# Softmax attention on one core: where the reciprocals of the row sums are multiplied in

## The chip, the cores and the metric

The kernel runs on one core of a Trainium2 chip. The metric is the time of one execution in microseconds (us), as the median of the runs shown. The engines are TensorE (PE, and PEld for its weight loads), VectorE (DVE), ScalarE (ACT), GpSimd (POOL) and SyncE (SP, which issues transfers here).

## The reference, cut to what matters

The program is one inference step of two layers for 512 prompt tokens and 64 sample tokens, width 1024, all in 32-bit floats. A layer has a gated feed-forward block (1024 to 2816 and back), one input projection into three groups of heads, their mixing, an output projection, a second feed-forward block and a gated embedding. The parts that the change touches are the two attentions:

```
# sliding window, 6 query heads, with a sink in the sum; latent attention, 6 heads
s = scores(q, k) * scale (+ bias, mask)
m = max(s);  e = exp(s - m);  p = e / sum(e)      # the sliding window adds exp(sink - m) to the sum
out = p @ v
```

## The kernel before, in words

Matrix products with weights run as three products of split numbers (high and low parts) in the helper `dense`, whose matmuls are line 1493; they are the feed-forward blocks and the projections. Between the input projections and the output projection of each layer lies the attention: 30 units (UNITS), five (v = 0 to 4) for each of six pairs of heads. Pairs 0 to 2 are the sliding window (units 0 to 14), pairs 3 to 5 the latent attention (units 15 to 29). A unit is a block of 128 queries of both heads of a pair, or, for v = 4, the 64 sample queries of both heads stacked on the 128 partitions. The keys of a unit are 128, 256, 256, 256 and 192 in the sliding window and 128, 256, 384, 512 and 576 in the latent attention, for each head.

A unit u goes through these steps. In the text they have the letters that stand ahead of them:

- S: TensorE computes the scores (`scores`, lines 1755 to 1763).
- B: in the sliding window VectorE adds distances and writes the scores to SBUF (`bias`, 1270 and 1272).
- M: VectorE takes the row maximum (`bound`, TENSOR_REDUCE of line 1287) and multiplies it by the negative scale (TENSOR_SCALAR of line 1289, two columns, or one for v = 4).
- E: ScalarE takes the exponential into `prob`, one instruction for each head, with the row sums (`softmax_exp`, 745 to 755).
- I: VectorE inverts the sums (`invert`, 1298).
- D: GpSimd multiplies the 128 x 128 identity by each head's reciprocals (`scale_identity`, 1435), into `scaled_id`.
- T: TensorE multiplies every 128-key tile of `prob` by that scaled identity, which turns the tile and divides it at once (`turn`, 1780 and 1783), into two PSUM banks that all units share.
- C: ScalarE copies the turned tiles to SBUF (`copy_t`, 766 to 770).
- W: TensorE multiplies them with the values (`weigh`, 1809).

The orders are written out by hand, and every engine works through its own list: TensorE S(u+3), T(u+1), W(u); ScalarE C(u+1), E(u+3), and after every fifth unit the copies of the outputs (`outputs`, 777 and 779); VectorE B(u+3), I(u+2), M(u+3), then its part of the outputs (`hid_lo`, 1304) and, in some units, the norm of the recurrent heads (`head_norm`, 1225 to 1236); GpSimd D(u). `prob`, `stat` and `scaled_id` have two buffers, used by even and odd units. E(u+3) waits for T(u+1), which reads the same buffer of `prob`. Ahead of each latent pair `project` (1718 to 1737) makes its queries, keys and values. A real transpose by TensorE already occurs in `turn_blocks` (1582).

Of the kernel before, what the change touches and what calls it, by code (L numbers as in the profile page):

```python
# [26 lines left out]
ALU = mybir.AluOpType  # L27
# [3 lines left out]
P = 128  # L31
# [171 lines left out]
def hybrid_step(nc, x_t, p_t, w_all, uq, ukv, par_d, logits_d, cos_sin, ident_d, ones_d, head_ones_d, comb_d,  # L203
# [3 lines left out]
    with ctx:  # L207
# [67 lines left out]
        def arena(i):  # L275

            m = Arena()
            xg_at, hid_at = region[i], region[1 - i]
            hid_lo_at = hid_at + KD * T_BYTES
            m.xg_hi = place(f"xg_hi_{i}", [P, KD, TOK], F32R, at=xg_at)  # L280
            m.xg_lo = place(f"xg_lo_{i}", [P, KD, TOK], F32R, at=xg_at + KD * T_BYTES)
            m.hid_hi = place(f"hid_hi_{i}", [P, KD, TOK], F32R, at=hid_at)
            m.hid_lo = place(f"hid_lo_{i}", [P, KD, TOK], F32R, at=hid_lo_at)
            m.out_raw = place(f"out_raw_{i}", [P, KD, TOK], at=hid_lo_at)
            m.tmp = place(f"tmp_{i}", [P, 2, TOK], at=hid_lo_at + 6 * T_BYTES)
            m.tq = place(f"tq_{i}", [P, TOK], at=hid_at + 2 * T_BYTES)
            m.cq1_sq = place(f"cq1_sq_{i}", [P, TOK], at=hid_at)
            m.kr = place(f"kr_{i}", [P, TOK], at=hid_at + T_BYTES)
            m.c_root = place(f"c_root_{i}", [P, TOK], at=hid_at + 2 * T_BYTES)
            m.A = place(f"A_{i}", [P, 2, N_HG, 64], at=hid_at + 3 * T_BYTES)  # L290
            m.swvT = place(f"swvT_{i}", [P, TOK], at=hid_at + 5 * T_BYTES)
            m.eG = place(f"eG_{i}", [P, 2, TOK], at=hid_at + 6 * T_BYTES)
            m.lv_q = m.eG
            m.qG = place(f"qG_{i}", [P, 2, TOK], at=hid_lo_at)
            m.fx = place(f"fx_{i}", [P, 2, TOK], at=hid_lo_at + 2 * T_BYTES)
            m.lv_e = place(f"lv_e_{i}", [P, 2, TOK], at=hid_lo_at + 2 * T_BYTES)
            m.vT = place(f"vT_{i}", [P, 2, TOK], at=hid_lo_at + 4 * T_BYTES)
            m.kdT = place(f"kdT_{i}", [P, 2, N_HG, 64], at=hid_lo_at + 4 * T_BYTES)
            m.kd = place(f"kd_{i}", [P, 2, TOK], at=hid_lo_at + 6 * T_BYTES)
            m.lv_k = m.kd  # L300
            m.y = place(f"y_{i}", [P, KD, TOK], at=hid_at)
            off = [xg_at]

            def over(name, shape):
                t = place(name, shape, at=off[0])
                off[0] += -(-int(np.prod(shape[1:])) * 4 // 32) * 32
                assert off[0] <= xg_at + 2 * KD * T_BYTES
                return t

            m.kT = over(f"kT_{i}", [P, 2, PROMPT + PAST + SAMPLE])  # L310
            m.qT = over(f"qT_{i}", [P, 2, TOK])
            m.prob = over(f"prob_{i}", [P, 2, 2, 512])
            m.probT = over(f"probT_{i}", [P, 2, 2, 512])
            m.scaled_id = over(f"scaled_id_{i}", [P, 2, 2, P])
            m.stat = over(f"stat_{i}", [P, 2, 8])
            m.ukv_w = over(f"ukv_w_{i}", [P, 3, 256])
            return m
# [43 lines left out]
        def ev(name, per, seed=0):  # L361
            return Event(ctx, nc, name, per, seed)
# [6 lines left out]
        silu_done = ev("silu_done", 44)  # L369
        prod_done = ev("prod_done", 44)  # L370
        hidhi_ready = ev("hidhi_ready", 44)
        hid_ready = ev("hid_ready", 44)
        xhi_ready = ev("xhi_ready", 32, 8)
        xg_ready = ev("xg_ready", 32, 8)
        sq_done = ev("sq_done", 28)
# [59 lines left out]
        bound_done = ev("bound_done", UNITS)  # L435
        exp_done = ev("exp_done", UNITS // 2)
        recip_done = ev("recip_done", UNITS)
        id_ready = ev("id_ready", UNITS)
        turned = ev("turned", UNITS)
        probT_ready = ev("probT_ready", UNITS)  # L440
        pv_done = ev("pv_done", UNITS)
# [416 lines left out]
        def _(dve):  # L858
# [81 lines left out]
            def ffn(L, f):  # L940
                roots = 1 if f == "ffn1" else 5
                for g, pairs in enumerate(FF_GROUPS):
# [3 lines left out]
                    def two_pairs(i, c, u, tile, first):  # L946
                        for pr in range(2):
                            step(L, c + 2 * pr, i)
                            if first and pr == 0:
                                step(L, c + 1, i)  # L950
                                inverse(L, f"{f}.norm", roots, r[:, :], 1 if f == "ffn1" else 3)

                            ug = u + 2 * pr + (1 if first and pr else 0)
                            scaled(L, ug, halves(gate[:, pr, :]), i).then_inc(drained.sem, 1)
                            if not (first and pr == 0):
                                step(L, c + 2 * pr + 1, i)
                            scaled(L, ug + 1, halves(val[:, pr, :]), i) \
                                .then_inc(drained.sem, 2 if first and pr == 0 else 1)
                            j = j0 + tile + pr
                            dve.wait_ge(drained.sem, drained.at(L, ug + 2, i * 4))  # L960
                            dve.wait_ge(silu_done.sem, silu_done.at(L, j + 1, i * 2))
                            dve.tensor_tensor(val[:, pr, :], gate[:, pr, :], val[:, pr, :], ALU.mult) \  # L962
                               .then_inc(prod_done.sem, 1)
                            dve.wait_ge(hidhi_ready.sem, hidhi_ready.at(L, j + 1, i * 2))
                            dve.tensor_tensor(m.hid_lo[:, tile + pr + i * 2, :], val[:, pr, :],  # L965
                                              m.hid_hi[:, tile + pr + i * 2, :].bitcast(F32), ALU.subtract) \
                               .then_inc(hid_ready.sem, 1)

                    if g == 0:
                        two_pairs(0, c0, u0, 0, True)  # L970
# [321 lines left out]
            def invert(L, u):  # L1292

                b, n = u % 2, 1 if unit(u)[2] == 4 else 2
                exp_wait(dve, L, u)
                if u >= 2:
                    dve.wait_ge(id_ready.sem, id_ready.at(L, u - 1))
                dve.reciprocal(m.stat[:, b, 6:6 + n], m.stat[:, b, 4:4 + n]).then_inc(recip_done.sem, 1)

            def outputs(L, pair, part):  # L1300
# [102 lines left out]
        def _(pool):  # L1403
# [17 lines left out]
                        pool.wait_ge(made.sem, made.at(L, US[norm] + 1))  # L1421
                    square(t, sq_done.at(L, 7 * set_no + t), acc_done.at(L, 8 * set_no + t))

            def scale_identity(L, u):

                b, n = u % 2, 1 if unit(u)[2] == 4 else 2
                if u == 0:
                    pool.wait_ge(k_placed.sem, k_placed.at(L, 2))
                else:
                    pool.wait_ge(id_ready.sem, id_ready.at(L, u))  # L1430
                if u >= 2:

                    pool.wait_ge(turned.sem, turned.at(L, u - 1))
                pool.wait_ge(recip_done.sem, recip_done.at(L, u + 1))
                pool.tensor_tensor(m.scaled_id[:, b, 0:n, :], ident[:, :].unsqueeze(1).to_broadcast([P, n, P]),  # L1435
                                   m.stat[:, b, 6:6 + n].unsqueeze(2).to_broadcast([P, n, P]), ALU.mult) \
                    .then_inc(id_ready.sem, 1)

            for L, m in enumerate(arenas):
                squares(L, 0, lambda t: pool.wait_ge(drained.sem, drained.at(L, US[f"ffn1.2.down{t}"] + 1)),  # L1440
# [14 lines left out]
                                     krs[64:96, lo:hi].unsqueeze(1).to_broadcast([32, 2, hi - lo])) \  # L1455
                        .then_inc(k_placed.sem, 1)
                for u in range(UNITS):
                    scale_identity(L, u)
                squares(L, 1, lambda t: pool.wait_ge(drained.sem, drained.at(L, US[f"out{t}"] + 1)), "cq.norm")
                squares(L, 2, lambda t: pool.wait_ge(drained.sem, drained.at(L, US[f"ffn2.2.down{t}"] + 1)),  # L1460
                        "ffn2.norm")
# [5 lines left out]
        def _(pe):  # L1467
# [46 lines left out]
            def ffn(L, f):  # L1514
                set_no = 0 if f == "ffn1" else 2
                for g, pairs in enumerate(FF_GROUPS):
# [20 lines left out]
                    with pe.Fori(0, KD // 4) as i:  # L1537
                        for q in range(4):
                            ready(L, d0 + q, v0 + q, i)
                            wait = (lambda k: pe.wait_ge(hid_ready.sem, hid_ready.at(L, j0 + k + 1))) \  # L1540
                                if q == 0 else None
                            dense(d0 + q, v0 + q, m.hid_hi, m.hid_lo, tuple(range(pairs)), wait=wait) \
                                .then_inc(made.sem, 1)
# [223 lines left out]
            def turn(L, u):  # L1767

                v, tiles = unit(u)[2], unit_tiles(u)
                pe.wait_ge(id_ready.sem, id_ready.at(L, u + 1))  # L1770
                if u:
                    pe.wait_ge(probT_ready.sem, probT_ready.at(L, u))
                by_itself(pe)
                flat = m.prob[:, u % 2, :, :].rearrange("p a n -> p (a n)")
                for i in range(len(tiles)):
                    if v == 4:
                        last = i == len(tiles) - 1
                        kn = 64 if last else P
                        to = ps[0:64, 7, 0:P] if last else ps[:, 6, P * i:P * i + P]
                        ins = pe.matmul(to, flat[:, P * i:P * i + kn], m.scaled_id[:, u % 2, 0, :], start=True, stop=True)  # L1780
                        continue
                    for a in range(2):
                        ins = pe.matmul(ps[:, 6 + a, P * i:P * i + P], m.prob[:, u % 2, a, P * i:P * i + P],  # L1783
                                        m.scaled_id[:, u % 2, a, :], start=True, stop=True)
                ins.then_inc(turned.sem, 1)

            def weigh(L, u):
# [245 lines left out]
```

## Time and profile before

| what | value |
|---|---|
| median of three runs | 2464.92 us (2464.24 to 2465.0) |
| span of the profiled execution, first to last instruction | 2462.1 us |
| median less span | 2.8 us |
| attention of layer 0, first scaled identity to first product of the output projection | 576.5 to 688.65 us |
| attention of layer 1, the same | 1793.1 to 1905.0 us |
| scaled identities | 60 on GpSimd |
| mean granted TensorE clock | 0.997 |

The span is that of one execution under the profiler. What lies around it (2.8 us) is taken as unchanged. Times in rows are microseconds from the start of that span, means of groups are nanoseconds.

### The profile page before, as it was taken

The page shows a single profiled execution, that of the slowest core. Times are in us where ns is not written, and L with a number is a line of the kernel's source. Part 1 is how long each engine was busy: PE and PEld are TensorE (multiplying, and loading weights), DVE is VectorE, ACT ScalarE, POOL GpSimd, SP SyncE. Part 2 cuts the span into 40 slices and gives each one's busy share as a digit, 9 for nine tenths or more (in the row PEclk, how much of TensorE's full clock was granted, in tenths as well). Part 3 has the DMA queues.
Part 4 walks back from the last instruction along what each step waited for, and adds up shares of the span by engine and source line. Part 5 has one row for each costly group of instructions (what it writes and reads, how often), then busy time and mean ns, then how long its engine had stood idle before and what let it go on. Part 6 is the DMA issues. An engine that isn't in the chain of part 4 may idle for free. (4 is left out here: it accounts for less than half of the span.)

```text
span 2462.1 us, 46461 instructions
## 1 busy us (share of the span) xinstructions
PE 2408.9 (98%) x19198; PEld 2341.7 (95%) x19198; DVE 1230.9 (50%) x1710; ACT 766.4 (31%) x1131; POOL 269.3 (11%) x194
## 2 busy tenths in 40 slices
PE   8999999998999999999999999999989999999997
PEld 8999999997799999999999999999967999999997
DVE  6434334787545434345754343457865453343456
ACT  4212223435533222223332121233465232221231
POOL 0000003101140000004300000040010400000043
PEclk9999999999999999999999999999999999999998
DMA  4322223211022222223223222232110222222231
GB/s 158 109 84 85 85 77 94 85 61 50 1 61 87 85 78 85 80 83 94 87 77 116 77 85 86 77 103 78 58 36 1 86 77 86 77 85 85 78 94 65
DMA packets 60284, 194.28 MB, mean 79 GB/s; under 512 B 9137, under 2 KB 13489, under 8 KB 60153
## 3 DMA queue, kind: packets, MB, share of 16 engines
q1 hardware_dynamic: 58864, 190.12, 25.1%
q10 hardware_dynamic: 1296, 2.38, 0.3%
q8 instruction: 94, 1.54, 0.3%
q14 instruction: 30, 0.24, 0.0%
HBM read 188.59 MB, written 3.88 MB: 78 GB/s over the span
## 5 line engine op out<-in xcount | busy, mean ns | idle before, releaser
L1493 PE MATMUL ps<-xg_hi,w_hi 128*128 128x288 f32 x3616 | 778.9, 297 | 12.5 <-DVE w_lo L870 11.1
L1493 PE MATMUL ps<-xg_lo,w_hi 128*128 128x288 f32 x3616 | 774.9, 296 | 0.0
L1493 PE MATMUL ps<-xg_hi,w_lo 128*128 128x288 f32 x3616 | 774.7, 296 | 0.0
L1493 PEld LDWEIGHTS ps<-xg_hi,w_hi 128*128 128x128 f32 x3616 | 583.1, 189 | 15.0 <-DVE w_lo L870 11.1
L1493 PEld LDWEIGHTS ps<-xg_lo,w_hi 128*128 128x128 f32 x3616 | 583.3, 189 | 0.0
L1493 PEld LDWEIGHTS ps<-xg_hi,w_lo 128*128 128x128 f32 x3616 | 583.0, 189 | 0.0
L870 DVE TENSOR_TENSOR w_lo<-w_raw,w_hi 128x1024 fp32r<-128x1024 f32 x344 | 427.6, 1244 | 235.4 <-ACT w_hi L576 229.8
L576 ACT ACTIVATE w_hi<-w_raw 128x1024 fp32r<-128x1024 f32 x344 | 360.4, 1049 | 388.6 <-PE ps L1493 388.0
L1493 PE MATMUL ps<-hid_hi,w_hi 128*128 128x288 f32 x1664 | 356.5, 296 | 0.0
L1493 PE MATMUL ps<-hid_lo,w_hi 128*128 128x288 f32 x1664 | 356.4, 296 | 0.0
L1493 PE MATMUL ps<-hid_hi,w_lo 128*128 128x288 f32 x1664 | 356.2, 296 | 0.0
L1493 PEld LDWEIGHTS ps<-hid_hi,w_hi 128*128 128x128 f32 x1664 | 268.1, 189 | 0.1
L1493 PEld LDWEIGHTS ps<-hid_hi,w_lo 128*128 128x128 f32 x1664 | 268.1, 189 | 0.0
L1493 PEld LDWEIGHTS ps<-hid_lo,w_hi 128*128 128x128 f32 x1664 | 268.1, 189 | 0.0
L981 DVE SCALAR_TENSOR_TENSOR h<-ps,h 128x576 f32 (+1 forms) x96 | 72.8, 758 | 279.0 <-PE ps L1493 278.5
L627 ACT ACTIVATE hid_hi<-val 128x576 f32 (+1 forms) x88 | 60.4, 686 | 475.9 <-DVE val L962 475.9
L1409 POOL TENSOR_TENSOR acc<-h 128x576 f32<-128x576 f32 x8 | 11.0, 1376 | 1620.9 <-DVE h L981 1561.1
L893 DVE TENSOR_TENSOR val<-ps,r 128x576 f32<-128x576 f32 x88 | 66.6, 757 | 217.3 <-PE ps L1493 217.3
L893 DVE TENSOR_TENSOR gate<-ps,r 128x576 f32<-128x576 f32 x103 | 78.0, 757 | 177.8 <-PE ps L1493 177.5
L623 ACT ACTIVATE gate<-gate 128x576 f32<-128x576 f32 x88 | 60.5, 687 | 339.5 <-DVE gate L893 339.5
L1414 POOL TENSOR_TENSOR acc<-acc,sq 128x576 f32<-128x576 f32 x55 | 120.0, 2183 | 4.3
L965 DVE TENSOR_TENSOR hid_lo<-val,hid_hi 128x576 f32 (+1 forms) x88 | 66.8, 759 | 84.9 <-ACT hid_hi L627 84.9
(223 smaller groups left out, 1597.2 us busy)
## 6 DMA issues: line engine op xcount, KB each, us to landing
w_raw<-w_all SPq DMA_DIRECT2D x344, 512.0 KB, 3.6
h<-x_t ACTq DMA_DIRECT2D x8, 288.0 KB, 7.6
y_t<-y SPq DMA_DIRECT2D x16, 144.0 KB, 1.9
uq_w<-uq SPq DMA_DIRECT2D x2, 768.0 KB, 5.3
p_raw<-p_t SPq DMA_DIRECT2D x2, 576.0 KB, 6.5
ukv_w<-ukv SPq DMA_DIRECT2D x2, 384.0 KB
ckv<-ckv_c SPq DMA_DIRECT2D x2, 256.0 KB, 5.3
ckv_o<-ckv SPq DMA_DIRECT2D x2, 256.0 KB, 3.8
```

Of the source, the lines that this page charges most:

```text
L576: act.activation(w_hi[:, s, :], w_raw[:, n % RAW_SLOTS, :], ACT.Copy).then_inc(whi_ready.sem, 1)
L623: act.activation(gate[:, pr, :], gate[:, pr, :], ACT.Silu).then_inc(silu_done.sem, 1)
L627: act.activation(m.hid_hi[:, tile + pr + i * 2, :], val[:, pr, :], ACT.Copy) \
L870: dve.tensor_tensor(w_lo[:, s, :], w_raw[:, n % RAW_SLOTS, :], w_hi[:, s, :].bitcast(F32), ALU.subtract).then_inc(wlo_ready.sem, 1)
L893: return dve.tensor_tensor(out, slot(u), halves(r[:, :]), ALU.mult)
L965: dve.tensor_tensor(m.hid_lo[:, tile + pr + i * 2, :], val[:, pr, :], m.hid_hi[:, tile + pr + i * 2, :].bitcast(F32), ALU.subtract) \
L981: dve.scalar_tensor_tensor(halves(h[:, t, :]), slot(v0 + q), 0.5, halves(h[:, t, :]), ALU.mult, ALU.add).then_inc(drained.sem, 1)
L1409: pool.tensor_tensor(acc[:, :], h[:, 0, :], h[:, 0, :], ALU.mult).then_inc(acc_done.sem, 1)
L1414: pool.tensor_tensor(acc[:, :], acc[:, :], sq[:, :], ALU.add).then_inc(acc_done.sem, 1)
L1493: ins = pe.matmul(ps[:, bank(u) + c, 0:HALF], w, m[:, k, c * HALF:(c + 1) * HALF], start=(k == kts[0] and i == 0), stop=(k == kts[-1] and ...
```

## The change

`scaled_id` goes away. GpSimd multiplies the probabilities themselves, in place in `prob`, by the reciprocals (`divide` in place of `scale_identity`), and `turn` uses TensorE's transpose with the plain identity in place of a matmul with the scaled one. The event that GpSimd signals is renamed (`weights_ready`); the renaming of `hid_ready` moves nothing.

```diff
-            m.scaled_id = over(f"scaled_id_{i}", [P, 2, 2, P])
...
-                    dve.wait_ge(id_ready.sem, id_ready.at(L, u - 1))
+                    dve.wait_ge(weights_ready.sem, weights_ready.at(L, u - 1))
...
-            def scale_identity(L, u):
-
-                b, n = u % 2, 1 if unit(u)[2] == 4 else 2
+            def divide(L, u):
+
+                b, n, nk = u % 2, 1 if unit(u)[2] == 4 else 2, unit_keys(u)
                 if u == 0:
                     pool.wait_ge(k_placed.sem, k_placed.at(L, 2))
-                else:
-                    pool.wait_ge(id_ready.sem, id_ready.at(L, u))
-                if u >= 2:
-
-                    pool.wait_ge(turned.sem, turned.at(L, u - 1))
                 pool.wait_ge(recip_done.sem, recip_done.at(L, u + 1))
-                pool.tensor_tensor(m.scaled_id[:, b, 0:n, :], ident[:, :].unsqueeze(1).to_broadcast([P, n, P]),
-                                   m.stat[:, b, 6:6 + n].unsqueeze(2).to_broadcast([P, n, P]), ALU.mult) \
-                    .then_inc(id_ready.sem, 1)
+                flat = m.prob[:, b, :, :].rearrange("p a n -> p (a n)")
+                prob = flat[:, 0:nk].unsqueeze(1) if n == 1 else m.prob[:, b, :, 0:nk]
+                pool.tensor_tensor(prob, prob, m.stat[:, b, 6:6 + n].unsqueeze(2).to_broadcast([P, n, nk]),
+                                   ALU.mult).then_inc(weights_ready.sem, 1)
...
-                pe.wait_ge(id_ready.sem, id_ready.at(L, u + 1))
+                pe.wait_ge(weights_ready.sem, weights_ready.at(L, u + 1))
...
-                        ins = pe.matmul(to, flat[:, P * i:P * i + kn], m.scaled_id[:, u % 2, 0, :], start=True, stop=True)
+                        ins = pe.transpose(to, flat[:, P * i:P * i + kn], ident[:, :])
...
-                        ins = pe.matmul(ps[:, 6 + a, P * i:P * i + P], m.prob[:, u % 2, a, P * i:P * i + P],
-                                        m.scaled_id[:, u % 2, a, :], start=True, stop=True)
+                        ins = pe.transpose(ps[:, 6 + a, P * i:P * i + P], m.prob[:, u % 2, a, P * i:P * i + P],
+                                           ident[:, :])
```

## Rows read from the trace of the kernel before

**Rows 1.** Stretches: length; busy PE, PEld, DVE, ACT, POOL; clock; DMA share, GB/s.
```profile
572.00:608.00 36.00, 29.99 (x306) 21.60 (x305) 26.66 (x98) 24.26 (x82) 8.50 (x16) 1.00 0.18 49
635.00:660.00 25.00, 24.21 (x177) 18.59 (x176) 17.38 (x26) 14.63 (x35) 2.85 (x5) 1.00 0.01 2
2445.00:2450.00 5.00, 2.65 (x7) 0.92 (x5) 4.69 (x9) 2.76 (x5) 0.00 (x0) 0.86 0.00 0
```

**Rows 2.** The list of waits: total us, times, longest.
```profile
PE ps L1783 <- POOL scaled_id L1435: 8.0, 12, 1.3
```

**Rows 3.** The turns and the transposes by tile and line: count, ns min/median/max.
```profile
L1783 PE MATMUL ps<-scaled_id,prob x408: 269/275/377, 577.3 to 1900.2; 128*128 128x128 f32 x136
...
L1780 PE MATMUL ps<-scaled_id,prob x84: 272/275/377, 586.4 to 1902.8; 128*128 128x128 f32 x60, 128*64 128x128 f32 x24
...
L1582 PE MATMUL ps<-ident,vT x20: 272/273/303, 482.4 to 1700.0; 128*128 128x128 f32 x16, 128*64 128x128 f32 x4
```

**Rows 4.** Timeline of TensorE: ten transposes, a turn, and what follows each.
```profile
482.42 1.29 PE L1582 MATMUL ps<-ident,vT 128*128 128x128 f32 x10 [0.28 <-DVE vT L893]
483.46 0.51 PE L1493 MATMUL ps<-xg_hi,w_hi 128*128 128x288 f32 x2
...
621.37 0.61 PE L1783 MATMUL ps<-scaled_id,prob 128*128 128x128 f32 x4
621.91 0.60 PE L1809 MATMUL ps<-probT,swv 128*64 128x64 f32 x8
```

**Rows 5.** GpSimd: two groups of its lines, one row of its timeline.
```profile
L1435 POOL TENSOR_TENSOR scaled_id<-ident,stat 128x256 f32<-128x256 f32 x48 | 29.4, 612 | 109.0 <-DVE stat L1298 107.5 <-PE ps L1783 1.5
L1449 POOL TENSOR_TENSOR sq<-cq 128x576 f32<-128x576 f32 x2 | 2.3, 1147 | 15.5 <-DVE cq L893 15.5
...
2442.68 1.43 POOL L1414 TENSOR_TENSOR acc<-acc,sq 128x576 f32<-128x576 f32 x1
```

**Rows 6.** Timeline of one round of the sliding window, units 6 and 7.
```profile
588.34 0.51 ACT L745 ACTIVATE prob<-score,stat 128x257 f32<-128x257 f32 x1 [0.58 <-DVE stat L1289]
...
589.46 0.17 DVE L1298 RECIPROCAL stat<-stat 128x2 f32<-128x2 f32 x1 [0.24 <-ACT prob L745]
...
589.80 0.61 POOL L1435 TENSOR_TENSOR scaled_id<-ident,stat 128x256 f32<-128x256 f32 x1 [1.57 <-DVE stat L1298]
590.25 0.19 DVE L1289 TENSOR_SCALAR stat<-stat 128x2 f32<-128x2 f32 x1
...
590.47 0.51 ACT L745 ACTIVATE prob<-score,stat 128x257 f32<-128x257 f32 x1 [0.77 <-DVE stat L1289]
```

**Rows 7.** Timeline: GpSimd beside small VectorE instructions, overlapped and alone.
```profile
584.86 0.40 POOL L1435 TENSOR_TENSOR scaled_id<-ident,stat 128x128 f32<-128x128 f32 x1 [1.36 <-DVE stat L1298]
585.04 0.24 DVE L1289 TENSOR_SCALAR stat<-stat 128x2 f32<-128x2 f32 x1
...
588.13 0.17 DVE L1289 TENSOR_SCALAR stat<-stat 128x2 f32<-128x2 f32 x1
...
594.67 0.61 POOL L1435 TENSOR_TENSOR scaled_id<-ident,stat 128x256 f32<-128x256 f32 x1 [2.12 <-DVE stat L1298]
...
594.85 0.51 DVE L1304 TENSOR_TENSOR hid_lo<-out_raw,hid_hi 128x64 fp32r<-128x64 f32 x1
...
606.12 0.22 DVE L1304 TENSOR_TENSOR hid_lo<-out_raw,hid_hi 128x64 fp32r<-128x64 f32 x1
```

**Rows 8.** Timeline of the widest latent units, 18, 23 and 28.
```profile
627.74 0.61 POOL L1435 TENSOR_TENSOR scaled_id<-ident,stat 128x256 f32<-128x256 f32 x1 [2.75 <-DVE stat L1298]
...
629.19 2.02 PE L1783 MATMUL ps<-scaled_id,prob 128*128 128x128 f32 x16 [0.36 <-issue]
631.05 2.11 PE L1698 MATMUL ps<-tmp,head_ones 128*128 128x288 f32 x8
...
657.23 2.02 PE L1783 MATMUL ps<-scaled_id,prob 128*128 128x128 f32 x16 [0.46 <-POOL scaled_id L1435]
...
682.16 2.02 PE L1783 MATMUL ps<-scaled_id,prob 128*128 128x128 f32 x16 [0.79 <-issue]
```

More of the change, by code:

```diff
@@ L371, in hybrid_step @@
         hidhi_ready = ev("hidhi_ready", 44)
-        hid_ready = ev("hid_ready", 44)
+        hweights_ready = ev("hweights_ready", 44)
         xhi_ready = ev("xhi_ready", 32, 8)
@@ L437, in hybrid_step @@
         recip_done = ev("recip_done", UNITS)
-        id_ready = ev("id_ready", UNITS)
+        weights_ready = ev("weights_ready", UNITS)
         turned = ev("turned", UNITS)
@@ L966, in two_pairs @@
                                               m.hid_hi[:, tile + pr + i * 2, :].bitcast(F32), ALU.subtract) \
-                               .then_inc(hid_ready.sem, 1)
+                               .then_inc(hweights_ready.sem, 1)
                     if g == 0:
@@ L1457, in _ @@
                 for u in range(UNITS):
-                    scale_identity(L, u)
+                    divide(L, u)
                 squares(L, 1, lambda t: pool.wait_ge(drained.sem, drained.at(L, US[f"out{t}"] + 1)), "cq.norm")
@@ L1539, in ffn @@
                             ready(L, d0 + q, v0 + q, i)
-                            wait = (lambda k: pe.wait_ge(hid_ready.sem, hid_ready.at(L, j0 + k + 1))) \
+                            wait = (lambda k: pe.wait_ge(hweights_ready.sem, hweights_ready.at(L, j0 + k + 1))) \
                                 if q == 0 else None
```

## The prediction

> **What bounds the kernel now.** I read the stretches first. In the attention of layer 0 TensorE is busy 29.99 of 36 us in the sliding window and 24.21 of 25 us in a latent pair, at a granted clock of 1.00 (2.4 GHz) in both [rows 1]. So a shorter turn can shorten the latent pairs, and the sliding window has another limit. The list of waits says the same from the other side: TensorE waited for GpSimd in 12 of 60 turns, 8.0 us in all [rows 2].
>
> The timeline of one round shows what the sliding window waits for [rows 6]. E(6) starts at 588.34, I(6) at 589.46, D(6) runs from 589.80 to 590.41. M(7) runs beside it, and its last step, the TENSOR_SCALAR, ends at 590.44. E(7) starts at 590.47. ScalarE and VectorE take turns, 2.13 us to a unit, and TensorE is not in that loop.
>
> The reader should look at the end of that TENSOR_SCALAR. It is 0.03 us behind the end of GpSimd's multiply. Another one, at 585.04, takes 0.24 us where one alone takes 0.17 and ends at 585.28, with the multiply ending at 585.26; a `hid_lo` at 594.85 takes 0.51 us where one alone takes 0.22, and ends at 595.36, behind a multiply that ends at 595.28 [rows 7]. I read this as GpSimd's multiply holding two kinds of VectorE instruction until it has ended: the two-column TENSOR_SCALAR from SBUF to SBUF, and an operation with two SBUF inputs. Today that costs almost nothing, since the multiply (0.61 us) ends just as the TENSOR_SCALAR would have ended (590.25 + 0.17 = 590.42).
>
> **The change part by part.** *The turn.* A matmul of 32-bit floats leaves two records: 408 for 2 layers x 3 pairs x 2 heads x (7 + 10) tiles = 204 matmuls, and 84 for the 42 of the sample units. A transpose leaves one: 20 for 2 layers x 2 x 5 blocks [rows 3]. From start to next start, ten transposes take 1.04 us, 0.104 each, and the turn of four records takes 0.54 [rows 4], that of sixteen 1.86 [rows 8]: (1.86 - 0.54) / 12 = 0.11 a record. So each of the 246 tiles gives back 0.11 us: 0.44 for a turn of four tiles, 0.9 for one of eight, 5.3 us of TensorE per layer in the sliding window (48 tiles) and 8.2 in the latent attention (75 tiles), 27 in both layers.
>
> *The multiply.* D now works on all keys. 256 columns take 0.612 us and 576 take 1.147 [rows 5], so 1.67 ns a column over a fixed 0.18: 1.04 us for 512 columns, 1.47 for 768, 1.90 for 1024, against 0.61; the first units (256) don't change, the sample units go from 0.40 [rows 7] to 0.50 and 1.15. This is the nearest row by operand (a full tensor by a broadcast `stat`). A sum in place of two full tensors takes 1.43 us for 576 columns [rows 5], 2.16 ns a column, which is the upper bound: 1.29 for 512, 1.85 for 768, 2.40 for 1024. No row goes below 1.67. I take 1.67.
>
> The Trainium skill (GPSIMD Engine Reference, Elementwise — side-by-side cycle accounting) puts a multiply with two inputs at about 2.6 cycles per element, 4497 ns for 2048. By that, about 1.2 to 1.3 us for 512 columns would be an estimate from that page, near the upper bound, and the sum would be that of the second rival below. The row with the broadcast operand is faster than that rule.
>
> *D and T together.* For a unit of 512 columns the turn starts 0.43 us later after I and lasts 0.44 less: its end, which releases C and then E two units on, stays. For the widest unit the multiply adds 1.28 and the turn gives 0.9, so 0.4 is lost where it is on the path. What is left is what the longer D holds up on VectorE, and what TensorE gives back where it sets the pace. The removed waits of GpSimd (its own order, and T(u-1) for the old buffer) cost nothing now: D waited for VectorE's reciprocal in nearly every case, as in each of its rows here [rows 5 to 8]. No transfer changes.
>
> *Sliding window, per layer.* D(6) would end at 590.84, the TENSOR_SCALAR at 590.87, E(7) at 590.90: +0.43. This happens twice in a pair, behind the units v = 1 and v = 2. Behind v = 3 the TENSOR_SCALAR has one column and is not held. With outputs between, a held `hid_lo` delays the next B and I by some 0.3 more, and the next turn, behind a D that starts later and lasts longer, delays an E by 0.35. Against that, E of a pair's first unit waits for scores that stand behind two turns on TensorE, and gets up to 2 x 0.44 back. Stepping the four lists forward with these durations, I get -0.3 for the first pair (its first long multiply lies beside ScalarE copies that E waits for anyway), +0.6 for the second, and T(13) 1.1 later at the end of the third, shorter by 0.44: the first `project` starts 0.7 later. Bounds: -2.6 (only the give-back, 3 x 0.88) and +3.3 (only the holds, 3 x 1.1). I take +0.7.
>
> *Latent pairs, per layer.* Here M waits for scores, so most multiplies lie beside TensorE's own work; the step to look at is the widest unit. Pair 3: T(14) and T(15) bring S(18) forward by 0.46, M(18) is held 0.4 by D(17), and D(18), at 627.74 before, starts at 628.14 and ends at 630.03; T(18) goes from 629.19 to 630.18, but is 0.9 shorter, so that what stood at 631.05 [rows 8] stands at 631.15. That is +0.1 against +0.7 on entry: -0.6. Pair 4: I(23) stands behind VectorE's norm of the recurrent heads, which moves forward with the scores by 0.66; D(23) is 1.28 longer; T(23) goes from 657.23 [rows 8] to 657.9 and gives back 0.9: on balance -0.2 against layer 0 before, so -0.3 in the pair. Pair 5: T(28) at 682.16 [rows 8] waited for a copy behind other ScalarE work, not for D, so the longer D(28) finds 0.7 us of cover; with the shorter turns T(28) starts near 681.3, and T(29), behind D(29), ends so that the output projection starts 1.5 earlier than before: -1.3 in the pair. Bounds: -8.2 (all of TensorE's saving) and +1.2 (three times 0.4). I take -2.2.
>
> *Sum.* +0.7 - 2.2 = -1.5 per layer, -3.0 in both. The profiled span was 2462.1, so 2459.1; the median of the runs lies 2.8 above that span, and with that kept the time is 2461.9, rounded to 2462.
>
> **The rivals.** *VectorE is not held (faster).* The coincident ends may be chance for the TENSOR_SCALAR: no hold there is longer than 0.07 us. Then the loop of 2.13 stays, the sliding window ends 0.4 early instead of 0.7 late, pair 3 gains 0.4 more, and the rest of the latent part stays about: -3.1 per layer, 2458.7. Against it stands the `hid_lo` of 0.51 [rows 7].
>
> *The multiply in place runs at 2.16 ns (slower).* Each D of 512 is 0.25 longer, of 768 0.38, of 1024 0.50. In the sliding window that adds 1.9 per layer (0.25 at each of about seven or eight places on the path), in the latent pairs about 0.9 each: 4.5, so +3.0 per layer and 2471. It takes the gain away from about 1.83 ns a column (1.5 / 4.5 of the way) and passes 0.2% from about 2.1. For it: the only row in place. Against: that row reads two full tensors.
>
> *TensorE's clock falls in the sliding window.* Without 5.3 of 30 us of work TensorE would rest more there. Before, it kept 1.00 at 29.99 busy of 36, and fell (0.86) in a stretch with 2.65 busy of 5 [rows 1]. A pair of five units has some 8.4 us of TensorE work left of 10.2 (16 tiles x 0.11 less); at 1.2 GHz that is up to 16.8 against the 12 that a pair takes, +4.9 x 6 pairs = +29, 2494. The Trainium skill (TensorE: Matmul & The Clock Gate, Part 4: PE-mode transpose) says that transposes don't count as work for the clock in the way matmuls do; by that rule this would be likelier. The ten transposes of rows 4 stand among matmuls and don't tell.
>
> *TensorE sets the pace everywhere.* Then 27 us go, 2438. The 2.13 loop without it speaks against.
>
> **How the numbers follow.** My forecast 0.48, VectorE not held 0.22, slow multiply 0.20, clock 0.06, TensorE alone 0.04. About 0.2% (4.9 us) is what a measurement of this kernel can tell from no change. The likeliest is a time within that, 2462, its own range 2459 to 2466. Faster takes most of the case that centres on 2458.7 (0.16), TensorE alone (0.04) and the lower tail of my forecast (0.10): 0.30. Slower takes over half of the slow multiply (0.13), the clock (0.06) and a tail (0.03): 0.22. Same keeps 0.48. The range takes in the first two rivals with 2 to 4 us about them, 2455 to 2473, and leaves out the last two.
>
> **What would show it.** Right: 246 records for the turns, near 0.11 us each; D at 1.04 us for 512 columns and 1.90 for 1024; the TENSOR_SCALAR at v = 2 and 3 ending just behind D, at 0.5 to 0.6 us; rounds of 2.56 us there; TensorE waiting for GpSimd ahead of T(18), T(23) and T(28); 0.7 lost by the first `project` and 1.5 won by the output projection in each layer. Wrong: multiplies near 1.3 us, TENSOR_SCALARs of 0.17 beside a running multiply, or a granted clock below 1.00 in the attention.

## The result and the profile after

| | before | after |
|---|---|---|
| median of 11 runs | 2465.0 us (2463.66 to 2465.4) | 2468.56 us (2464.42 to 2475.79) |
| profiled execution, and its span | span 2462.1 us | 2472.09 us, span 2470.3 us |
| mean granted clock of the profiled execution | 0.997 | 0.987 |
| attention of layer 0, first turn to first product of the output projection | 111.36 us | 116.84 us |
| attention of layer 1, the same | 111.01 us | 113.10 us |

The ratio is 1.0019 with an interval of 1.0011 to 1.0028: some 4 to 5 us slower by that ratio and 3.6 by the medians, where I forecast 3 faster. The runs after are spread over 11 us, those before over 2, and the profiled execution after lies 3.5 us above its median, so what its trace shows of the loss is more than the median has.

The stretches say why first. These are the stretches of after (length; busy PE, PEld, DVE, ACT, POOL; clock; DMA share, GB/s): two of [rows 1], then four of 5 us each:

```profile
572.00:608.00 36.00, 28.26 (x254) 17.18 (x254) 28.53 (x97) 23.05 (x78) 12.22 (x15) 0.84 0.18 53
635.00:660.00 25.00, 23.40 (x149) 16.11 (x147) 14.03 (x21) 15.47 (x35) 4.27 (x4) 0.95 0.00 0
...
602.00:607.00 5.00, 2.88 (x26) 1.53 (x24) 4.10 (x12) 3.86 (x13) 2.08 (x2) 1.00 0.00 0
607.00:612.00 5.00, 4.48 (x20) 3.38 (x21) 2.48 (x9) 2.98 (x11) 1.04 (x1) 0.50 0.01 3
...
657.00:662.00 5.00, 2.55 (x25) 1.55 (x21) 4.93 (x8) 3.57 (x10) 2.42 (x2) 0.96 0.00 0
662.00:667.00 5.00, 4.12 (x13) 3.45 (x14) 2.67 (x2) 1.54 (x3) 0.73 (x1) 0.50 0.01 3
```

The clock was 1.00 in both long stretches before [rows 1]; it is 0.84 and 0.95 now. Behind five microseconds in which TensorE was busy for 2.88 or 2.55, the next five run at 0.50, the lower level of 1.2 GHz, although TensorE is busy for most of them. The sliding window has such falls earlier too (0.64 and 0.68 in 592 to 602). A busy sum at half speed is stretched, so 28.26 of 36 us is less work than it looks.

What the lower level costs is best seen on the same eight records of `project` at the end of the sliding window. The timeline of TensorE before, and then after (start, duration, instruction, idle time ahead and what ended it):

```profile
607.04 1.13 PE L1783 MATMUL ps<-scaled_id,prob 128*128 128x128 f32 x8 [0.76 <-POOL scaled_id L1435]
608.01 2.11 PE L1718 MATMUL ps<-cq,uq_w 128*128 128x288 f32 x8
609.95 1.88 PE L1726 MATMUL ps<-ckv,ukv_w 128*128 128x512 f32 x4
```

```profile
609.66 1.09 PE L1778 MATMUL ps<-ident,prob 128*128 128x128 f32 x4 [0.41 <-POOL prob L1431]
610.54 3.75 PE L1713 MATMUL ps<-cq,uq_w 128*128 128x288 f32 x8
614.12 1.88 PE L1721 MATMUL ps<-ckv,ukv_w 128*128 128x512 f32 x4
```

From start to next start they take 3.58 us instead of 1.94. And the turn of four transposes ahead of them takes 0.88 there; the same turn at the full clock, in the first filling below, takes 0.47.

The other steps came out as written. The turns by tile and line (count, ns least, median, most), the multiplies by line and shape (busy, mean ns, idle ahead), and the list of waits (us in all, times, longest) of after:

```profile
L1778 PE MATMUL ps<-ident,prob x204: 270/274/473, 578.0 to 1908.7; 128*128 128x128 f32 x102
L1775 PE MATMUL ps<-ident,prob x42: 270/273/437, 586.7 to 1911.1; 128*128 128x128 f32 x30, 128*64 128x128 f32 x12
```

```profile
L1431 POOL TENSOR_TENSOR prob<-prob,stat 128x512 f32<-128x512 f32 x24 | 25.0, 1041 | 38.4 <-DVE stat L1297 38.4
L1431 POOL TENSOR_TENSOR prob<-prob,stat 128x1024 f32<-128x1024 f32 x6 | 11.4, 1893 | 12.8 <-DVE stat L1297 12.8
...
L1431 POOL TENSOR_TENSOR prob<-prob,stat 128x768 f32<-128x768 f32 x6 | 8.8, 1468 | 11.9 <-DVE stat L1297 11.9
```

```profile
PE ps L1778 <- POOL prob L1431: 24.5, 22, 3.0
...
PE ps L1775 <- POOL prob L1431: 0.8, 1, 0.8
```

One record for a tile where there were two [rows 3]: 204 + 42 = 246. The multiplies take 1.04, 1.47 and 1.89 us. TensorE now waits 25.3 us for GpSimd instead of 8.0 [rows 2], and the longest wait is 3.0 instead of 1.3: these waits are among the rests behind which the clock falls (the sliding window has others, of up to 1.0 us, ahead of W). One round of the sliding window, on all engines but TensorE, shows the hold:

```profile
588.58 0.51 ACT L744 ACTIVATE prob<-score,stat 128x257 f32<-128x257 f32 x1 [0.99 <-DVE stat L1288]
...
589.70 0.17 DVE L1297 RECIPROCAL stat<-stat 128x2 f32<-128x2 f32 x1 [0.44 <-ACT prob L744]
589.79 0.67 DVE L1286 TENSOR_REDUCE stat<-score 128x2 f32<-128x514 f32 x1
589.95 1.04 POOL L1431 TENSOR_TENSOR prob<-prob,stat 128x512 f32<-128x512 f32 x1 [1.56 <-DVE stat L1297]
590.49 0.53 DVE L1288 TENSOR_SCALAR stat<-stat 128x2 f32<-128x2 f32 x1
...
591.05 0.51 ACT L744 ACTIVATE prob<-score,stat 128x257 f32<-128x257 f32 x1 [1.11 <-DVE stat L1288]
```

D(6) ends at 590.99, the TENSOR_SCALAR 0.03 us later; the round from E to E is 2.47 us instead of 2.13 [rows 6].

### The profile page after: what moved, and what is told of

It reads as the page before. It is cut to its first block and busy times, and to the rows that moved or that the text cites. A ratio compares the mean times of both kernels' runs of the same rounds, so it can differ in the third digit from the quotient of the medians.

```text
span 2470.3 us, 45911 instructions
## 1 busy us (share of the span) xinstructions
PE 2401.2 (97%) x18952; PEld 2323.0 (94%) x18952; DVE 1242.8 (50%) x1710; ACT 766.5 (31%) x1131; POOL 297.6 (12%) x194
```

## Experiments

Two theories stood against each other once the clock was seen. Theory 1: the clock falls because TensorE has less to do and longer rests, whatever it does in between. Theory 2: it falls because a transpose does not keep it up as a matmul does. Line numbers below are those of each kernel, and TO and PROB stand for the operands of the calls in `turn`. Each kernel was timed in five rounds beside before on its own chip, whose median there was 2464.39 to 2464.78 us; gains and losses below are against that one (after: +3.6). After itself was not timed again on these chips; the nearest to it there, the run below with the hold taken away, has the same clock as the trace of after, 0.987, on the chip of the first filling. Clocks and stage times by position are from one profiled execution of each kernel.

**The multiply alone.** The probabilities are multiplied in place, and the turn is a matmul by the plain identity.

```diff
-    ins = pe.transpose(TO, PROB, ident[:, :])
+    ins = pe.matmul(TO, PROB, ident[:, :], start=True, stop=True)
```

> One part of the change alone: GpSimd multiplies the probabilities in place, TensorE still turns them by a matmul, now with the plain identity (two records a tile). If the turns by transpose bring the clock down, the granted clock of the attention goes back to at least 0.99 here and the time is that of longer multiplies with nothing given back: about +6 us per layer over the first kernel, 2477. If TensorE's waits for the multiply bring it down, the clock stays below 0.97 in the attention, since those waits remain (about 1.5 us ahead of the widest turns), and the time is above 2480. If neither matters and the multiplies' waits alone cost the time, the clock is as in the first kernel and the time about 2477.

2471.38 us (2470.61 to 2472.25), ratio 1.0028 (1.0017 to 1.0038), clock 0.997; attention 114.62 and 114.61 us. So the longer multiplies cost 7.0 us when the turns keep their length, less than I expected, and they cost no clock. Its stretch of the sliding window:

```profile
572.00:608.00 36.00, 28.85 (x296) 20.60 (x296) 28.89 (x97) 24.34 (x82) 12.21 (x15) 1.00 0.18 49
```

**The transposes alone.** Before, with transposes by the plain identity; the scaled identity is still made, but unread, so the output lacks the division by the sums.

```diff
-    ins = pe.matmul(TO, PROB, m.scaled_id[...], start=True, stop=True)
+    ins = pe.transpose(TO, PROB, ident[:, :])
```

> The other part alone: TensorE turns by its transpose with the plain identity, GpSimd still makes the scaled identities (0.61 us), which nobody reads, so the output is not divided by the sums. If the waits for the multiply bring the clock down, it stays at 0.99 or more in the attention and the time falls by some 6 us per layer, to about 2452. If the transposes themselves bring it down, the attention's clock is below 0.95 as in the changed kernel and the time is 2456 to 2464.

2454.66 us (2453.26 to 2455.67), ratio 0.9957 (0.9944 to 0.9971), median clock of its runs 0.992. The turns give 9.7 us even though the clock falls; in layer 0 it falls in the sliding window and not in the latent pairs, in layer 1 in both:

```profile
572.00:608.00 36.00, 28.29 (x262) 16.98 (x258) 26.74 (x100) 24.33 (x82) 8.97 (x16) 0.86 0.18 52
...
635.00:660.00 25.00, 22.59 (x155) 15.65 (x154) 18.03 (x27) 14.73 (x35) 2.85 (x5) 1.00 0.00 1
...
1850.00:1876.00 26.00, 23.59 (x160) 16.97 (x160) 17.99 (x28) 14.73 (x35) 2.89 (x6) 0.93 0.00 1
1876.00:1906.00 30.00, 28.01 (x241) 23.06 (x240) 14.14 (x25) 17.04 (x39) 4.35 (x7) 0.94 0.06 19
```

The parts don't add: +7.0 and -9.7 would be -2.7, and together they gave +3.6.

**After, with the rests filled.** 29 matmuls of the identity by itself per layer (the expectations round that to 30), into a bank that the turn overwrites, ahead of the wait for GpSimd. They compute nothing that is used.

```diff
+def fill(count):
+    for _ in range(count):
+        pe.matmul(ps[:, 6, 0:P], ident[:, :], ident[:, :], start=True, stop=True)
...
-    pe.wait_ge(weights_ready.sem, weights_ready.at(L, u + 1))
     if u:
         pe.wait_ge(probT_ready.sem, probT_ready.at(L, u))
+        fill({1: 2, 6: 4, 11: 4, 13: 1, 18: 5, 23: 8, 28: 5}.get(u, 0))
+    pe.wait_ge(weights_ready.sem, weights_ready.at(L, u + 1))
```

> The changed kernel with 2 to 8 matmuls of the identity by itself, into the bank that the turn then overwrites, ahead of the turns of units 1, 6, 11, 13, 18, 23 and 28, at the place where TensorE would wait for the multiply (30 of them a layer, 0.22 us each). They compute nothing that is used. If TensorE's rests bring the clock down and the clock costs the time that was not forecast, the granted clock returns to above 0.99 in the attention and the time goes to the forecast, 2461 to 2464. If transposes don't count or the waits cost the time by themselves, the clock stays below 0.95 and the time at 2468 or more.

2463.51 us (2461.38 to 2465.54), ratio 0.9996 (0.9987 to 1.0005), clock 0.996. That is 0.9 below before, where after is 3.6 above: more work on TensorE won 4.4 us. Its attentions took 109.23 and 110.87 us in the profiled execution, the fastest of the eleven (2461.38 us); in layer 1 the clock still fell in the last pair (0.94 in 1876 to 1906). The stretches:

```profile
572.00:608.00 36.00, 29.13 (x283) 19.13 (x284) 29.55 (x97) 24.86 (x83) 12.35 (x15) 0.95 0.17 49
608.00:635.00 27.00, 24.25 (x147) 17.24 (x146) 11.75 (x22) 16.19 (x38) 5.52 (x5) 1.00 0.01 2
635.00:660.00 25.00, 23.16 (x168) 16.89 (x167) 18.66 (x26) 14.75 (x35) 6.16 (x5) 1.00 0.00 1
```

**The rests filled with transposes.** The same places, with two transposes of the identity for each of those matmuls.

```diff
-    for _ in range(count):
-        pe.matmul(ps[:, 6, 0:P], ident[:, :], ident[:, :], start=True, stop=True)
+    for _ in range(2 * count):
+        pe.transpose(ps[:, 6, 0:P], ident[:, :], ident[:, :])
```

> The filler run again, at the same places, but with 60 transposes of the identity per layer in place of 30 matmuls (about the same length on TensorE). Theory 1 (any work keeps the clock): 2461 to 2465 us at 0.996, as with the matmuls. Theory 2 (transposes do not keep it as matmuls do): clock below 0.991, 2467 us or more.

2463.31 us (2461.04 to 2465.4), ratio 0.9995 (0.9986 to 1.0004), clock 0.996; attention 110.24 and 110.35. Transposes fill as well as matmuls do. The sliding window of it:

```profile
572.00:608.00 36.00, 27.51 (x284) 17.37 (x284) 30.46 (x101) 24.75 (x83) 13.43 (x16) 1.00 0.19 53
```

**Each tile turned twice.** After, with every transpose issued two times into the same place.

```diff
-    ins = pe.transpose(TO, PROB, ident[:, :])
+    for _ in range(2):
+        ins = pe.transpose(TO, PROB, ident[:, :])
```

> After, but each tile is transposed twice into the same place, so a turn of four tiles takes TensorE about 0.9 us, as the matmul turn did (0.92), with no matmul in it. Theory 1 (TensorE merely has 27 us less to do, and any work would keep its clock): as with the multiply and matmul turns, 2471 us at a mean granted clock of 0.996 to 0.997. Theory 2 (what TensorE does in a transpose does not keep its clock as a matmul does): the clock stays at 0.990 or lower, and the time goes above 2474, since the longer turns are then also partly at half speed.

2471.47 us (2469.68 to 2472.04), ratio 1.0026 (1.0016 to 1.0036), clock 0.997: the time and the clock of the multiply with matmul turns (one fall is left in its trace, 0.94 in 660 to 690). Theory 2 falls with this and the run before it.

**The same filling in before, as a control**, with the `fill` of the matmuls ahead of the wait for the scaled identity:

```diff
-    pe.wait_ge(id_ready.sem, id_ready.at(L, u + 1))
     if u:
         pe.wait_ge(probT_ready.sem, probT_ready.at(L, u))
+        fill({1: 2, 6: 4, 11: 4, 13: 1, 18: 5, 23: 8, 28: 5}.get(u, 0))
+    pe.wait_ge(id_ready.sem, id_ready.at(L, u + 1))
```

> The kernel before with the same filling matmuls at the same places, as a control. If they help only by the clock, before has nothing to gain, since its clock is 0.997: 2464 to 2467 us (a filling that outlasts its wait costs up to a few tenths each). If they helped in some other way, it would come out near 2460.

2472.41 us (2471.71 to 2472.72), ratio 1.0033 (1.0021 to 1.0045), clock 0.997: 8 us slower. Where the clock is full already, the 29 matmuls only cost. The upper end of 2467 was too low: before has fewer rests for them.

**Filling at the widest turns alone, and in the sliding window alone.**

```diff
-    fill({1: 2, 6: 4, 11: 4, 13: 1, 18: 5, 23: 8, 28: 5}.get(u, 0))
+    fill({18: 5, 23: 8, 28: 5}.get(u, 0))                  # one kernel
+    fill({1: 2, 6: 4, 11: 4, 13: 1}.get(u, 0))             # the other
```

> After, with the filling matmuls only ahead of the three widest turns (units 18, 23, 28). If the rests ahead of the widest turns cost most of what the clock took: 2464 to 2466 us, and 1.00 in the latent pairs with falls left in the sliding window. If the sliding window's shorter turns cost most: 2466.5 to 2468, clock 0.990 or less.

> The complement: after, with the filling matmuls only in the sliding window (units 1, 6, 11, 13). Together with the run before it should add up to what both gave (5 us): if the widest turns cost most, 2466 to 2468 here; if the sliding window did, 2464 to 2465.5 with the latent pairs still falling below 1.00.

2465.55 us (2464.24 to 2468.64) and 2465.55 us (2464.5 to 2467.93), both with a ratio of 1.0004 (0.9995 to 1.0013). Both are 1.1 above before: each wins 2.4 us, and 2.4 + 2.4 is about the 4.4 of both together, so the sliding window and the widest turns share the loss. The first row of each fence is the sliding window, the second a latent pair; widest turns first, then the sliding window:

```profile
572.00:608.00 36.00, 28.37 (x256) 17.25 (x256) 28.39 (x98) 23.45 (x79) 12.07 (x15) 0.84 0.19 52
...
635.00:660.00 25.00, 21.85 (x150) 15.18 (x149) 15.44 (x23) 15.86 (x36) 4.84 (x5) 1.00 0.00 1
```

```profile
572.00:608.00 36.00, 29.00 (x287) 18.64 (x284) 30.05 (x100) 24.56 (x82) 13.02 (x16) 0.95 0.18 52
...
635.00:660.00 25.00, 21.16 (x146) 15.13 (x147) 17.86 (x26) 14.27 (x35) 6.17 (x5) 0.95 0.00 1
```

The clock follows the place: 0.84 and 1.00 with the widest turns filled, 0.95 and 0.95 with the sliding window filled, where the 0.95 of the sliding window lies near its start. So do the times: from T(0) to the first `project` the two layers took 32.37 and 32.25 us with the widest turns filled, 30.43 and 30.44 with the sliding window filled. Both traces are of the slowest of the eleven executions (2468.64 and 2467.93 us), so the falls in them are more than the medians have.

**The hold taken away.** After, with the bound's two-column TENSOR_SCALAR as two of one column.

```diff
-    dve.tensor_scalar(m.stat[:, b, 2:2 + n], m.stat[:, b, 0:n], ...).then_inc(bound_done.sem, 1)
+    for a in range(n):
+        ins = dve.tensor_scalar(m.stat[:, b, 2 + a:3 + a], m.stat[:, b, a:a + 1], ...)
+    ins.then_inc(bound_done.sem, 1)
```

> The changed kernel with the TENSOR_SCALAR of two columns written as two of one column each. If GpSimd's multiply holds the two-column form, the rounds of the sliding window behind v = 1 and v = 2 go from 2.5 back to 2.2 us and the time falls by 2 to 4 us, to about 2465, more where the clock recovers. If the longer rounds have another cause, the rounds stay at 2.5 and the time at 2468.6.

2471.37 us (2468.55 to 2471.7), ratio 1.0025 (1.0015 to 1.0035), clock 0.987: no faster than after, a miss. Its timeline of the same round:

```profile
590.85 1.04 POOL L1433 TENSOR_TENSOR prob<-prob,stat 128x512 f32<-128x512 f32 x1 [1.61 <-DVE stat L1299]
591.39 0.21 DVE L1289 TENSOR_SCALAR stat<-stat 128x1 f32<-128x1 f32 x2
591.52 0.39 DVE L1269 COPY score<-sink 128x2 f32<-128x2 f32 x1
591.64 0.51 ACT L744 ACTIVATE prob<-score,stat 128x257 f32<-128x257 f32 x1 [0.80 <-DVE stat L1289]
```

The hold is real: two one-column instructions take 0.21 us beside the running multiply, and E starts at 591.64, ahead of the multiply's end at 591.89. The next two-column instruction, the COPY of the sinks, is held instead, and ends at 591.91 after 0.39 us (0.16 in the round of after). The round shrank from 2.47 to 2.16 us here, but the clock still fell, and the time did not follow. The step is shown; its price by itself isn't, since the clock moved over it.

**The change in the latent attention alone.** The sliding window keeps the scaled identity, made by `divide` as before, and the matmul turn.

```diff
+def in_place(u):
+    kind, _, v = unit(u)
+    return kind == "mla"
...
-    ins = pe.transpose(TO, PROB, ident[:, :])
+    if in_place(u):
+        ins = pe.transpose(TO, PROB, ident[:, :])
+    else:
+        ins = pe.matmul(TO, PROB, m.scaled_id[...], start=True, stop=True)
```

> The sliding window goes back to the scaled identity and matmul turns; only the latent attention multiplies in place and transposes. My steps without a clock loss: the sliding window's +0.7 per layer goes, the latent part gives about 2.2 per layer, so 2460 to 2461 us at 0.996. If the clock still falls behind the waits ahead of the widest turns (about 3 us per layer in the trace after): 2463 to 2467 at 0.990 to 0.993, with 1.00 in the sliding window and less in the latent pairs.

2467.83 us (2463.39 to 2470.35), ratio 1.0009 (1.0 to 1.0018), median clock 0.992; 0.8 above the upper end of what I gave for a falling clock. The clock is 1.00 in the sliding window, and falls behind the waits of the widest units:

```profile
572.00:608.00 36.00, 30.00 (x307) 21.45 (x304) 26.80 (x99) 24.27 (x82) 8.68 (x16) 1.00 0.18 51
...
655.00:660.00 5.00, 1.82 (x18) 1.47 (x19) 4.97 (x8) 3.35 (x9) 1.89 (x1) 1.00 0.00 0
660.00:665.00 5.00, 5.00 (x17) 3.56 (x16) 2.00 (x2) 1.02 (x1) 0.00 (x0) 0.66 0.01 3
```

**The narrower latent units alone.** The widest unit also keeps the scaled identity.

```diff
-    return kind == "mla"
+    return kind == "mla" and v != 3
```

> As the one before, but the widest latent units (512 keys) also keep the scaled identity and the matmul turn, so that TensorE no longer waits 2 to 3 us for a multiply there. 11 tiles per latent pair remain with transposes, 11 x 0.11 = 1.2 us per pair, 7.3 in six pairs if all of it lies on the path. Theory 2a (the rests of TensorE ahead of the widest turns cost the clock): clock 0.996 or 0.997, 2458 to 2462. Theory 2b (turns by transpose alone cost it): clock below 0.993 and 2463 or more.

2462.56 us (2461.05 to 2464.78), ratio 0.999 (0.9981 to 0.9999), clock 0.996. This is 5.3 us below the run before it, by three units in a layer, and the one whole version whose interval lies below before. It gave about 2 of the 7 us that its 11 tiles a pair free on TensorE. By stage, pair 3 took 0.7 us less than before in both layers and pair 5 1.0 and 0.4 less, but pair 4 took 1.1 and 1.5 more. Falls are left there, behind T(23) in both layers, and in layer 1 also near T(0) and in the last pair. In layer 0 T(23) waits 1.9 us for the scaled identity and, through it, for VectorE's reciprocals of the recurrent heads:

```profile
655.00:660.00 5.00, 3.15 (x20) 2.98 (x17) 3.93 (x6) 2.03 (x7) 0.61 (x1) 0.77 0.00 0
```

**That version with 11 filling matmuls a layer.**

```diff
+        fill({1: 2, 18: 4, 23: 5}.get(u, 0))
```

> The version that was below both kernels (multiply in place and transpose only in the narrower latent units), with 11 of the filling matmuls per layer ahead of the turns of units 1, 18 and 23, where its trace still shows falls of the clock (0.77 and 0.89 behind T(23) in layer 0). If the rests there cost the clock: 0.997 and 2459 to 2461 us. If those falls were by chance or are not filled by so few: 2462 to 2463.

2464.2 us (2462.14 to 2465.64), ratio 0.9998 (0.9989 to 1.0007), clock 0.996. A miss: the clock was at 0.996 without the filling, and the filling cost at least what it brought. In the profiled execution pair 4 won 0.7 and 1.1 us against the version without it, and pair 3 lost 0.9 to the four matmuls ahead of T(18). Five of its eleven executions reached 0.997 or 0.998 and took 2462.14 to 2464.71 us, the others 0.996 and 2463.91 to 2465.64.

## Why the prediction was wrong

**The step that failed is that TensorE keeps its clock.** The sum priced every TensorE step at a granted clock of 1.00, and gave the fall a chance of 0.06, with the sliding window as its place. It fell there and behind the waits for D(18), D(23) and D(28), which the prediction itself named as new. The filling shows the cause: with the rests filled, by matmuls or by transposes, the clock is back at 0.996 and the time at 2463.3 to 2463.5, in the range and 1.5 us from the forecast. Against before on the same chip that wins 4.4 to 5.0 of the 6.6 us by which the median missed. Executions of one kernel say the same without an edit: after took 2464.42 us at 0.991 and 2475.79 at 0.985, and the change in the latent attention alone 2463.39 at 0.996 and 2467.83 to 2470.35 at 0.992.

That the filled kernels come so near the forecast is in part luck: where the clock was full, the sliding window came out about 0.8 better than its term and the latent pairs 0.4 worse (below), and the filling and the falls that are left cost something on top.

**What the rival had right and wrong.** The condition was right: less TensorE work in the sliding window is enough, as the transposes alone show (0.86 there). Its size was not, and its place was half of it: the waits ahead of the widest turns cost as much as the sliding window, as the two half fillings show. It priced 29 us, all low-speed work on the path. From the stretches of after between 572 and 690 us and 1788 and 1906 us, the share below 1.00 is (36 x 0.16 + 27 x 0.12 + 25 x 0.05 + 30 x 0.13 + 36 x 0.09 + 26 x 0.13 + 26 x 0.07 + 30 x 0.06) / 0.5 = 49 us at the low level. I count about 11 us of that as longer steps on the path (7.3 and 3.5 in the two layers), from steps like the `project` above; the rest, by that count, lies where the loop of E and M sets the pace. The first filling agrees: its layer 0 took 7.6 and 3.9 us less than the two layers of after. All this is of the profiled execution, 3.5 us above the median. Multiplies alone (no fall) and transposes alone (falls in the sliding window of both layers and in the latent pairs of layer 1) suggest why the two parts together lose more than their sum: the multiplies make the rests and the transposes take away the work between them.

**Transposes as work.** By the Trainium skill (TensorE: Matmul & The Clock Gate, Part 4: PE-mode transpose) transposes would not count as work for the clock in the way that matmuls do. The runs here differ: turned twice, the tiles kept 0.997 without a matmul in the turn, and 58 transposes a layer filled the rests as 29 matmuls did.

**The sliding window, +0.7 a layer.** The stage reaches from T(0) to the first `project`. In after it took 32.56 us instead of 30.72 in layer 0 and 31.42 instead of 30.37 in layer 1: +1.84 and +1.05, with the clock at 0.50 and 0.56 toward its end. TensorE's timeline of layer 1 before and after, and of layer 0 of the first filling:

```profile
1793.89 0.68 PE L1783 MATMUL ps<-scaled_id,prob 128*128 128x128 f32 x4 [1.28 <-POOL scaled_id L1435]
...
1824.26 2.11 PE L1718 MATMUL ps<-cq,uq_w 128*128 128x288 f32 x8
```

```profile
1800.04 0.41 PE L1778 MATMUL ps<-ident,prob 128*128 128x128 f32 x2 [1.28 <-POOL prob L1431]
...
1831.46 2.58 PE L1713 MATMUL ps<-cq,uq_w 128*128 128x288 f32 x8
```

```profile
577.06 0.41 PE L1784 MATMUL ps<-ident,prob 128*128 128x128 f32 x2 [1.29 <-POOL prob L1431]
...
607.00 0.63 PE L1784 MATMUL ps<-ident,prob 128*128 128x128 f32 x4 [0.24 <-POOL prob L1431]
607.47 2.11 PE L1713 MATMUL ps<-cq,uq_w 128*128 128x288 f32 x8
```

With the sliding window filled, in the three kernels that do it, the stage took 30.39 to 30.44 us in both layers, at a clock of 1.00 but for a fall near T(0) in two of the six: -0.3 and +0.05 to before, where +0.7 was forecast. T(13) starts 29.94 us behind T(0) in the first filling, where it was 29.75 and 29.40 before: 0.2 and 0.5 later, not 1.1. So this term was too high by some 0.8 a layer, and the time is nearer to the -0.4 of the rival without a hold, although the hold is there.

The step behind it is "twice in a pair". In layer 0 of the first filling the rounds behind v = 1 of pairs 2 and 3, from E to E, take 2.47 us instead of 2.13, as the hold asks. Those behind v = 2 took 2.62 before and take 2.62 still: ScalarE is busy there with the outputs and with C, and E(8) follows straight on C. (Pair 1 has one hold that counts, as forecast.) VectorE and ScalarE in pair 2, before, and then in the first filling:

```profile
592.38 0.19 DVE L1289 TENSOR_SCALAR stat<-stat 128x2 f32<-128x2 f32 x1
...
592.61 0.58 ACT L770 ACTIVATE probT<-ps 128x512 f32<-128x512 f32 x1
...
593.09 0.50 ACT L745 ACTIVATE prob<-score,stat 128x257 f32<-128x257 f32 x1
```

```profile
592.08 0.53 DVE L1288 TENSOR_SCALAR stat<-stat 128x2 f32<-128x2 f32 x1
...
592.32 0.58 ACT L769 ACTIVATE probT<-ps 128x512 f32<-128x512 f32 x1
...
592.79 0.50 ACT L744 ACTIVATE prob<-score,stat 128x257 f32<-128x257 f32 x1
```

The held TENSOR_SCALAR ends at 592.61, still ahead of E(8). So the hold lengthens one round of a pair there, not two, and by 0.34 us where 0.43 was forecast.

The hold itself was as read from [rows 6, 7], and the one-column run confirms it: beside a running multiply the two-column TENSOR_SCALAR takes 0.53 us, two of one column 0.21 together. By the Trainium skill (SBUF — State Buffer, Who interferes with whom) a copy or TENSOR_SCALAR that uses VectorE's second pair of ports waits for the whole of a GpSimd instruction that was issued first; the held TENSOR_SCALAR and COPY agree.

**The latent pairs, -2.2 a layer.** In layer 1, with what I count for the clock taken off, the pairs gave -0.7, +0.3 and -2.0 against the forecast -0.6, -0.3 and -1.3. That is -2.4 in all. Layer 0 of the first filling, at a clock of 1.00 in all three pairs, gave -0.8, +0.25 and -1.3, so -1.8. Pair 4 missed by 0.6: T(23) waits behind D(23), and I(23) behind VectorE's reciprocals of the recurrent heads, so nothing that came earlier reached it. These are counts from one execution; the filled kernels bear out the size only roughly. Their attentions lie 2.1 and 0.1 (matmuls), 1.1 and 0.7 (transposes) below before, 1.0 on average where 1.5 was forecast, and they pay for what the filling itself takes; the 0.1 is of the layer whose last pair took 29.90 us with the clock falling, against 28.25 in the other.

**The other terms.** 0.11 us a tile, 1.67 ns a column and no extra wait of D but for I: right, and the rivals of the slow multiply and of the free VectorE are both out. TensorE does not set the pace everywhere: the transposes without the longer multiplies gave 9.7 us of 27, though some of that went to their lower clock.

**What stays open.** How much rest is needed, and when, isn't settled: the clock of one and the same kernel differs from execution to execution, and layer 0 lost more than layer 1 in the profiled run. Nor is the price of the hold by itself over the whole kernel: no run took it away at a full clock.

## What to carry to other kernels

Where TensorE has waits anyway, work taken from it is not free: look at the granted clock by stretch, and price what comes right behind the new rests (here 2.0 to 3.0 us ahead of the widest turns, and about 1.0 each in the sliding window) at the lower level as well. Take the faster form only where the work that pays for it is hidden: the narrower units alone gained 0.1% where the whole change lost 0.2%. A few idle matmuls in the rests tell at once whether the clock is the cause, with the same filling in the old kernel as a control.

## What the runs showed of the hardware

- The granted clock fell to the 1.2 GHz level (0.50 in 607 to 612 and 662 to 667) behind stretches with 2.88 and 2.55 of 5 us busy, and transposes held it as matmuls did (0.997 with all tiles turned twice).
- In the profiled execution 49 us at the lower level cost about 11 us of time by my count; the share on the path decides, not the mean clock.
- A two-column COPY from SBUF to SBUF was held by GpSimd's multiply like the two-column TENSOR_SCALAR (0.39 instead of 0.16 us), and a one-column TENSOR_SCALAR was not.
